# Padding the sample tokens' products to 128 rows, and starting V's products on the rounded half, in a two-layer streaming encoder

## The chip, the cores and the metric

One core of one Trainium2 chip runs the whole step as one program. The metric is the device time of that program in microseconds, the median of several executions. TensorE (PE) multiplies, VectorE (DVE), ScalarE (ACT) and GpSimd (POOL) do the rest, SyncE (SP) issues the weight transfers. PEld is TensorE's loader of stationary operands, which works beside its products.

## The reference

576 tokens (512 of a new stream, 64 of a running one, the "sample") pass two layers of width 1024. Cut to what matters here:

```python
# layer 0: state-space mixer, in chunks; per group of 4 heads
cb     = einsum('btgn,bsgn->btsg', C, B)
y_diag = einsum('btsg,btsgr,bsgrp->btgrp', cb, decay, xdt)
h_new  = h * exp(a_last) + einsum('bsgn,bsgr,bsgrp->bgrpn', B, w_in, xdt)
# layer 1: chunked gating MLP
h = gelu(x @ w_in + b_in); u, v = h[..., :2048], h[..., 2048:]
v = layer_norm(v, ln_g, ln_b)
s = einsum('gts,bnsgc->bntgc', tril(w_s), v_blocks) + b_s
out = (u * s) @ w_out
# after each mixer, and after each squared-ReLU MLP (1024 -> 4096 -> 1024)
x = layer_norm(alpha * x + f(x))
```

## The kernel before, in words

Activations lie with features on the 128 partitions and the 576 tokens along the free axis. Each large product is split: an operand is rounded to a TensorE format ("hi", `wh`, `xh`, `hh`) and the remainder kept ("lo", `wl`, `xl`, `hl`), and hi·hi + hi·lo + lo·hi is summed. A **unit** is one 128x1024 block of weights; `unit` (line 645 in the profile) multiplies it by all tokens in two halves of 288 columns, two banks of PSUM taking turns: 48 products. `products` (lines 631 to 633) does one half alone. Units come in a fixed order through a ring of four buffers; SP loads one when `gemm_done` says that a buffer is free, and POOL (from layer 0's end on) splits it, lines 550 to 553. The order of work on each engine is written out by hand, and semaphores join the engines.

Three places matter.

**The state-space groups** (0 to 452 us, eight of about 50 us). The tokens form four chunks of 128 and one of 64, in `ORDER`: the sample chunk is taken second (`n == 1`). `state_product` (L797), `inter` (L804) and `intra` (L813) are plain float32 products, each issued as two matmuls. For the sample chunk, `state_product` and `intra` contract over 64 partitions, so the trace calls them 64\*128 and 64\*64 where the others are 128\*128 and 128\*64 (rows \* columns of the array). DVE prepares their operands in `operands` (`btok`, `xdt`, `xw`, `dec`; two buffers by `n % 2`).

**The entry into V.** After layer 0's last product, `first_unit(1)` does one half of a gate unit, then the column sums of the layer norm (`deferred_sums`, L663, L665), then the other half; a second gate unit follows. Meanwhile DVE and ACT compute mean and deviation (L1786, L1792, L1856, L1858, L1231, L1233, L1861) and then, tile by tile, the normed input: L1880, L1883 centre it, ACT L1252 rounds it (`xn_hi`), L1253 writes it whole, DVE L1889 takes the remainder (`xn_lo`). `v_first` multiplies the first 512 columns of V for five token tiles `t` (four of 128, `t == 4` of 64), over eight `k`, three parts each (L912, L913, L914), into one bank per token tile; DVE adds the bias (L2059), ACT applies gelu (L1370, `v_gelu`). Three more blocks follow (`v_block`), whose first product on a token tile waits for that tile's gelu.

**The mixing stage** (1050 to 1160 us). For each of 16 tiles `k`, `spatial` multiplies V's normed tile (`vm`, four blocks of 128 tokens, L966, and the 64 sample tokens, L967) by the masked spatial weights, a gate unit between. The rows of `vm` and of the weights that the sample does not use are zero already. DVE's `mix` and `uv_low` (L2121) follow, and `residual_first` (L1690, L1693) frees the banks of the output projection's first units.

Of the kernel before, what the change touches and what calls it, by code (L numbers as in the profile page):

```python
# [11 lines left out]
P = 128  # L12
# [13 lines left out]
Q = 128  # L26
# [238 lines left out]
class Memory:  # L265


    def __init__(self, nc, ctx):
# [275 lines left out]
def pool_program(pool, m, A):  # L544
    S = m.sem

    def split(u, s, arrived):

        pool.wait_ge(m.w_in[s], arrived)
        pool.tensor_tensor(m.tick[:, 1:2], m.tick[:, 0:1], m.tick[:, 0:1], ALU.add)  # L550
        pool.tensor_scalar(m.wh[:, s], m.wraw[:, s], 1.0, 1.0, ALU.mult, ALU.mult).then_inc(S.w_hi, 1)  # L551
        pool.wait_ge(S.w_hi, u + 1)
        pool.tensor_tensor(m.wl[:, s], m.wraw[:, s], m.wh[:, s], ALU.subtract).then_inc(S.w_ready, 1)  # L553

    def split_one(u):
        split(u, u % RING, 16 * (u // RING + 1))

    def run(u0, n):

        with pool.Fori(0, n) as i:  # L560
            for j in range(RING):
                u = u0 + j
                split(4 * i + u, u % RING, 16 * i + 16 * (u // RING + 1))

    def square_b6(n, u0):

        u = u0 + 6
# [24 lines left out]
    pool.affine_select(out=m.causal[:, :], in_=m.causal[:, :], compare_op=ALU.is_ge, fill=0.0, base=0,
                       pattern=[[1, P]], channel_multiplier=-1).then_inc(S.consts, 1)
    pool.wait_ge(S.w_ready, U_POOL)
    for u in range(U_POOL, U_POOL + 2):
        split_one(u)
    run(U_POOL + 2, (U_FFN0 - U_POOL - 2) // RING)
    norm(0, U_FFN0)
    run(U_FFN0 + 4, (U_E - U_FFN0) // RING - 1)
    norm(1, U_E)  # L600
    pool.wait_ge(S.w_ready, U_V + 4)
    pool.wait_ge(S.xn_lo, KT)
    pool.wait_ge(S.early_gelu, EARLY)
    pool.tensor_scalar(m.x4[:, :, :].rearrange("p k (j c) -> p j k c", j=2), m.h2[:, :, 0:KT, TP:T], 1.0, 1.0,
                       ALU.mult, ALU.mult).then_inc(S.x4_ready, 1)
    for u in range(U_V + 4, U_E + 8):
        split_one(u)
    pool.wait_ge(S.ws_in, 16)
    pool.affine_select(out=m.wst[:, :, :], in_=m.wst[:, :, :], compare_op=ALU.is_ge, fill=0.0, base=0,
                       pattern=[[0, 8], [1, BLK]], channel_multiplier=-1).then_inc(S.ws_masked, 1)  # L610
    run(U_E + 8, (U_FFN1 - U_E) // RING - 2)
    norm(2, U_FFN1)
    run(U_FFN1 + 4, (UNITS - U_FFN1) // RING - 1)

    for h in range(2):
        pool.wait_ge(S.end_mr, h + 1)
        for k in range(1, KT, 2):
            pool.wait_ge(S.end_scaled, 4 * h + k // 2 + 1)
            pool.tensor_tensor(m.na[:, k % 4], m.na[:, k % 4], m.mr[:, h], ALU.subtract).then_inc(S.end_centred_pool, 1)
# [4 lines left out]
def tensor_program(pe, m, A):  # L624
# [168 lines left out]

    def state_product(g, n):

        q, k = cols(n)[1], n % 2
        mm(state_out(m, n), m.btok[0:q, k, :], m.xw[0:q, k, :].rearrange("p (h d) -> p h d", d=HD), start=True, stop=True)  # L797

    def inter(g, n):

# [6 lines left out]
    def intra(g, n):  # L807

        q, k = cols(n)[1], n % 2
        yb = m.ps[:, 5 if n == 1 else 6, :]  # L810
        for e in range(HPG):
            j, p = e // 2, e % 2
            last = mm(yb[p * HD:(p + 1) * HD, j * Q:j * Q + q], m.xdt[0:q, k, e * HD:(e + 1) * HD],  # L813
                      m.dec[0:q, k, e, 0:q], start=True, stop=True)
        last.then_inc(S.s_done, 1)

    def first_chunks_out(g):
# [20 lines left out]
    def mean_squares(g):  # L838

        pe.wait_ge(S.sq_lo, g + 1)  # L840
        for h in range(2):
            for j, part in enumerate((m.sq_parts[:, 1], m.sq_parts[:, 0])):
                last = mm(m.ps[:, 6 + h, 0:HT], m.ones_r[:, :], part[:, h * HT:(h + 1) * HT],
                          start=j == 0, stop=j == 1)
        last.then_inc(S.ms_done, 1)
# [56 lines left out]
    first_unit(1, U_E)  # L902
    run_few(U_E + 1, EARLY - 1, m.xh_ext, m.xl_ext, ext_half)

    def v_products(t, kp, kk):

        n = TS if t == 4 else P
        s, k = (U_V + kp) % RING, 2 * kp + kk
        out = m.ps[0:n, V_BANK[t], :]
        x_hi, x_lo = m.hh[:, k, t * P:t * P + n], m.hl[:, k, t * P:t * P + n]  # L910
        w_hi, w_lo = m.wh[:, s, kk * 512:kk * 512 + 512], m.wl[:, s, kk * 512:kk * 512 + 512]
        mm(out, x_hi, w_hi, start=(k == 0), stop=False)  # L912
        mm(out, x_hi, w_lo, start=False, stop=False)  # L913
        return mm(out, x_lo, w_hi, start=False, stop=(k == KT - 1))  # L914

    def v_tail(kp, kk):

# [9 lines left out]
    def v_first():  # L927

        pe.wait_ge(S.d_mean, 2)
        pe.wait_ge(S.d_var, 3)  # L930
        for k in range(KT):
            pe.wait_ge(S.xn_lo, k + 1)
            pe.wait_ge(S.w_ready, U_V + k // 2 + 1)
            for t in (1, 2, 3, 4, 0) if k == 0 else range(NTOK):
                if (k, t) == (0, 0):
                    pe.wait_ge(m.slot_evac[U_E % 2], slot_turn(U_E) + 1)
                last = v_products(t, k // 2, k % 2)
                if t == 4 and k % 2:
                    last.then_inc(S.gemm_done, 1)
                elif t < 4 and k == KT - 1:  # L940
                    last.then_inc(S.v_done, 1)

    def v_block(b):

        for kp in range(4):
            pe.wait_ge(S.w_ready, 4 * b + (U_V + kp + 1))
            for t in range(NTOK):
                if kp == 0:
                    pe.wait_ge(S.v_gelu, 5 * b + (t - 4))
                for kk in range(2):  # L950
# [11 lines left out]
    def spatial(k, j, ws):  # L962

        pe.wait_ge(S.vm_ready, k + 1)
        for t in range(4):
            mm(m.ps[:, 4 + 2 * j, t * BLK:(t + 1) * BLK], m.vm[:, j, t, :], ws, start=True, stop=True)  # L966
        mm(m.ps[:, 5 + 2 * j, 0:TS], m.vm[0:TS, j, 4, :], ws[0:TS, 0:TS], start=True, stop=True).then_inc(S.mix_done, 1)  # L967

    pe.wait_ge(S.v_gelu, 5 * 3 + 1)
    run_few(gate_unit(2), 1, m.hh, m.hl)  # L970
# [465 lines left out]
def vector_program(dve, m, A):  # L1436
# [30 lines left out]
    weight_lo(3)  # L1467
    dve.wait_ge(S.x_lo, KT)
    dve.memset(m.raw[:, :, 0:HALO], 0.0).then_inc(S.raw_zero, 1)


    d = m.dtt
# [37 lines left out]
    def conv(g, j):  # L1510
# [10 lines left out]
            cp(dst, r[:, at:at + HALO]).then_inc(S.ctail_ready, 1)  # L1521
        if j == 0:
            wait(dve, S.silu_ready, 4 * g)
            dve.wait_ge(S.raw_zero, 1)
        ts(a, r[:, 0:CONV], m.cpar[:, j, 0:1], m.cpar[:, j, 4:5], ALU.mult, ALU.add).then_inc(S.conv_tap, 1)
        for k in range(1, 4):
            dve.wait_ge(S.conv_tap, 16 * g + (4 * j + k))
# [66 lines left out]
    def operands(g, n):  # L1594
# [7 lines left out]
        tt(m.cbm[0:q, k, 0:q], b[0:q, 0:q], m.causal[0:q, 0:q], ALU.mult).then_inc(S.cbm_ready, 1)  # L1602
        cp(m.btok[0:q, k, :], b[0:q, P:2 * P])
        xt = b[0:q, 2 * P:4 * P].rearrange("p (h d) -> p h d", d=HD)
        tt(m.xdt[0:q, k, :].rearrange("p (h d) -> p h d", d=HD), xt, spread(m.gdt[0:q, c, :], HD), ALU.mult)
        dve.wait_ge(S.dtw_ready, g + 1)
        tt(m.xw[0:q, k, :].rearrange("p (h d) -> p h d", d=HD), xt, spread(m.dtw[0:q, c, :], HD),
           ALU.mult).then_inc(S.xw_ready, 1)
        dve.wait_ge(S.dec_exp, 5 * g + (n + 1))
        dve.wait_ge(S.cbm_ready, 5 * g + (n + 1))  # L1610
# [160 lines left out]
    def block(u0, kind, n=0):  # L1771

        if kind == "first":
            with dve.Fori(0, 4) as i:
                residual_first(u0, i, 0, x=(m.hh, m.hl))
                residual_first(u0, i, 1, x=(m.hh, m.hl))
        else:
# [363 lines left out]
    for k in range(16):  # L2141
        mix(k)
        if k < 14:
            norm_v(k + 2)
            spatial_bias(k + 2)
        uv_low(k)
        if k in (2, 6):
            rows_scaled(k // 6)
        elif k in (3, 7):
            rows_shifted(k // 7)  # L2150
    block(U_CMOUT, "first")
    dve.wait_ge(S.vrow_out, 16 * 2)
    layer_norm(2, U_CMOUT + 8)
# [141 lines left out]
```

## Time and profile before

| | |
|---|---|
| three runs | 1685.74, 1685.97, 1685.99 us; median 1685.97 |
| profiled execution | 1686.04 us, span 1684.3 us, 31332 instructions |
| PE busy | 1666.2 us (99% of the span), 12242 matmuls |
| PEld, DVE, ACT, POOL busy | 1619.5, 925.8, 526.4, 696.3 us |
| granted TensorE clock, mean | 0.997 |

The span runs from the program's first to its last instruction; the profiled execution's own time is 1.7 us above it. Matmuls are pipelined: one that the profile shows for 0.29 us starts 0.13 us after the one before, so busy time says little of the pace; start times do.

### The profile page before, as it was taken

The numbers are of one execution on the slowest core, as the hardware profiler recorded it, in microseconds if no ns is written. First come the engines' busy times: TensorE is split into PE (matmuls) and PEld (weight loads), VectorE is DVE, ScalarE is ACT, GpSimd is POOL, SyncE is SP. The second block draws the span as 40 slices with busy tenths as digits, with TensorE's granted clock in tenths as the row PEclk, the third lists the DMA queues.
The fourth block names the chain that finished last, engine by engine and source line by source line (L and its number), as shares of the span: only waits on it lengthen the run. The fifth ranks groups of instructions, "written<-read, shape, count | busy, mean of one in ns | idle before, by whom it ended". The sixth has DMA issues, their size and how long they took to land.

```text
span 1684.3 us, 31332 instructions
## 1 busy us (share of the span) xinstructions
PE 1666.2 (99%) x12242; PEld 1619.5 (96%) x12242; DVE 925.8 (55%) x1716; ACT 526.4 (31%) x883; POOL 696.3 (41%) x577
## 2 busy tenths in 40 slices
PE   9999999999999999999999999999999999999996
PEld 9999999999999999999999888999999999999996
DVE  7789999999856441312216724887265431313226
ACT  4555545565214330312202502211024321303105
POOL 0000000000456665555555365554556655555652
PEclk9999999999999999999999999999999999999998
DMA  5223333223222222222222323222222222222222
GB/s 196 77 98 101 101 101 100 89 76 101 84 88 76 83 80 88 78 85 88 77 85 89 121 79 100 82 70 70 82 88 76 79 83 88 77 86 88 77 86 69
DMA packets 44454, 149.16 MB, mean 89 GB/s; under 512 B 5057, under 2 KB 10817, under 8 KB 43073
## 3 DMA queue, kind: packets, MB, share of 16 engines
q1 hardware_dynamic: 37888, 129.98, 23.9%
q10 hardware_dynamic: 6464, 17.74, 3.4%
q8 instruction: 74, 1.21, 0.3%
q14 instruction: 28, 0.22, 0.0%
HBM read 142.55 MB, written 5.15 MB: 88 GB/s over the span
## 4 chain that ended last, share of the span: by engine, by line
PE 97%; DVE 1%; ACT 1%; DMA 0%; issue 0%; ACTq 0%; DVEq 0%
PE ps L645 79%; PE ps L912 2%; PE ps L913 2%; PE ps L914 2%; PE ps L631 2%; PE ps L633 2%; PE ps L632 2%; PE ps L813 1%; PE ps L797 1%; PE ps L804 1%; PE ps L791 1%; PE ps L789 1%; PE ps L966 1%; DMA xr<-x 0%; PE ps L967 0%
## 5 line engine op out<-in xcount | busy, mean ns | idle before, releaser
L645 PE MATMUL ps<-h,wh 128*128 128x288 f32 x2944 | 505.6, 293 | 0.0
L553 POOL TENSOR_TENSOR wl<-wraw,wh 128x1024 fp32r<-128x1024 f32 x184 | 448.1, 2435 | 15.4
L645 PEld LDWEIGHTS ps<-h,wh 128*128 128x128 f32 x2944 | 427.0, 188 | 1.5 <-issue 0.4
L550 POOL TENSOR_TENSOR tick<-tick 128x1 f32<-128x1 f32 x184 | 44.5, 242 | 907.5 <-DMA wraw<-wstream 475.1
L645 PE MATMUL ps<-xh,wh 128*128 128x288 f32 x1888 | 409.2, 298 | 0.6 <-DVE r L1690 0.6
L645 PE MATMUL ps<-xl,wh 128*128 128x288 f32 x1888 | 406.6, 296 | 0.0
L645 PE MATMUL ps<-xh,wl 128*128 128x288 f32 x1888 | 405.9, 296 | 0.0
L645 PE MATMUL ps<-h,wl 128*128 128x288 f32 x1472 | 311.1, 293 | 0.0
L645 PEld LDWEIGHTS ps<-xh,wh 128*128 128x128 f32 x1888 | 304.6, 189 | 2.1 <-issue 2.0
L645 PEld LDWEIGHTS ps<-xh,wl 128*128 128x128 f32 x1888 | 305.6, 189 | 0.0
L645 PEld LDWEIGHTS ps<-xl,wh 128*128 128x128 f32 x1888 | 304.8, 189 | 0.0
L645 PEld LDWEIGHTS ps<-h,wl 128*128 128x128 f32 x1472 | 234.7, 188 | 0.0
L1769 DVE TENSOR_TENSOR r<-ps,r 128x576 f32 (+1 forms) x70 | 53.1, 758 | 308.8 <-PE ps L645 295.8
L551 POOL TENSOR_SCALAR wh<-wraw 128x1024 fp32r<-128x1024 f32 x184 | 198.5, 1079 | 0.0
L1973 DVE SCALAR_TENSOR_TENSOR ta<-mean,cd,ps 128x576 f32<-128x576 f32 x64 | 52.1, 813 | 231.2 <-ACT cd L1321 231.2
L1321 ACT ACTIVATE cd<-ps 128x2 f32<-128x2 f32 x64 | 10.9, 170 | 322.3 <-PE ps L645 322.3
L1323 ACT ACTIVATE rl<-ta,cd 128x576 f32<-128x576 f32 x64 | 49.8, 779 | 117.0 <-DVE ta L1976 117.0
L1528 DVE SCALAR_TENSOR_TENSOR acc<-raw,cpar,acc 128x579 f32<-128x579 f32 x96 | 79.0, 823 | 3.4
L1445 DVE TENSOR_TENSOR wl<-wraw,wh 128x1024 fp32r<-128x1024 f32 x55 | 67.0, 1219 | 1.5 <-ACT wh L1008 0.9
L1008 ACT ACTIVATE wh<-wraw 128x1024 fp32r<-128x1024 f32 x55 | 58.4, 1061 | 21.2 <-DMA wraw<-wstream 20.8
L1199 ACT ACTIVATE sqm<-r 128x576 f32<-128x576 f32 (+1 forms) x24 | 15.0, 627 | 152.1 <-DVE r L1769 136.2
L1993 DVE TENSOR_TENSOR h<-hq,h 128x576 f32 (+1 forms) x64 | 56.3, 880 | 6.4 <-ACT h L1328 6.2
(255 smaller groups left out, 2001.4 us busy)
## 6 DMA issues: line engine op xcount, KB each, us to landing
wraw<-wstream SPq DMA_DIRECT2D x240, 512.0 KB, 3.4
acb<-acum_scratch ACTq DMA_DIRECT2D x8, 1152.0 KB, 6.0
out_y<-r SPq DMA_DIRECT2D x8, 288.0 KB, 2.3
xr<-x ACTq DMA_DIRECT2D x4, 288.0 KB, 6.3
xr<-x SPq DMA_DIRECT2D x4, 288.0 KB, 6.6
hs<-ssm_in ACTq DMA_DIRECT2D x8, 128.0 KB, 6.0
out_ssm_s<-hsn ACTq DMA_DIRECT2D x8, 128.0 KB, 6.0
out_ssm_p<-hp ACTq DMA_DIRECT2D x8, 128.0 KB, 1.9
```

The source lines that it names most:

```text
L550: pool.tensor_tensor(m.tick[:, 1:2], m.tick[:, 0:1], m.tick[:, 0:1], ALU.add)
L551: pool.tensor_scalar(m.wh[:, s], m.wraw[:, s], 1.0, 1.0, ALU.mult, ALU.mult).then_inc(S.w_hi, 1)
L553: pool.tensor_tensor(m.wl[:, s], m.wraw[:, s], m.wh[:, s], ALU.subtract).then_inc(S.w_ready, 1)
L631: mm(out, w_hi, x[0], start=start, stop=False)
L645: last = mm(m.ps[:, 2 * s + h, 0:moving.shape[-1]], part, moving, start=(k, n) == (0, 0), stop=(k, n) == (KT - 1, 2))
L1008: f(m.wh[:, u % RING], m.wraw[:, u % RING], ACT.Copy).then_inc(S.w_hi, 1)
L1323: f(m.rl[:, j], m.ta[:, j], ACT.Relu, bias=m.cd[:, j, 1:2], scale=-1.0).then_inc(S.rl_ready, 1)
L1445: tt(m.wl[:, s], m.wraw[:, s], m.wh[:, s], ALU.subtract).then_inc(S.w_ready, 1)
L1528: stt(a, r[:, k:k + CONV], m.cpar[:, j, k:k + 1], a, ALU.mult, ALU.add).then_inc(S.conv_tap, 1)
L1769: tt(r, bank_pair(m, s), r, ALU.add).then_inc(m.slot_evac[s], 1)
L1973: stt(halves(ta), m.mean[:, :, :], m.cd[:, j, 0:1], bank_pair(m, u % 2), ALU.mult, ALU.subtract).then_inc(m.slot_evac[u % 2], 1)
L1993: tt(one(m.hl, k), m.hq[:, j], one(m.hh, k), ALU.subtract).then_inc(S.hid_lo, 1)
```

## The change

It gives the sample chunk buffers of its own (`xdt1`, `xw1`), zeroed once at the start, and lets all products of the sample in `state_product`, `intra` and `spatial` contract over 128 partitions, the upper 64 of which hold zeros on at least one side. `mean_squares`, `v_first` and two of four steps of `v_block` get another order of products; `v_first` needs only `xn_hi` for its first two parts. POOL waits in the layer norm ahead of V, and one residual tile moves ahead of `uv_low(15)`.

```diff
+        self.xdt1 = put("xdt1", [P, HPG * HD], offset=l0 + 14 * T * 4 + 20 * Q)
+        self.xw1 = put("xw1", [P, HPG * HD], offset=l0 + 14 * T * 4 + 28 * Q)
+def chunk_x(m, n):
+    return (m.xdt1, m.xw1) if n == 1 else (m.xdt[:, n % 2], m.xw[:, n % 2])
# pool: norm(n, u0)
+        if n == 1:
+            pool.wait_ge(S.sum2_ready, 10 * n + 10)
         split_one(u0 + 2)
+        if n == 1:
+            pool.wait_ge(S.d_var, 2 * n + 2)
         split_one(u0 + 3)
# tensor: state_product, intra, mean_squares
-        mm(state_out(m, n), m.btok[0:q, k, :], m.xw[0:q, k, :]...
+        mm(state_out(m, n), m.btok[:, n % 2, :], xw[:, :]...
-            last = mm(yb[...], m.xdt[0:q, k, e * HD:(e + 1) * HD], m.dec[0:q, k, e, 0:q], start=True, stop=True)
+            last = mm(yb[...], xdt[:, e * HD:(e + 1) * HD], m.dec[:, k, e, 0:q], start=True, stop=True)
-        for h in range(2):
-            for j, part in enumerate((m.sq_parts[:, 1], m.sq_parts[:, 0])):
+        for j, part in enumerate((m.sq_parts[:, 1], m.sq_parts[:, 0])):
+            for h in range(2):
# tensor: v_first
-            pe.wait_ge(S.xn_lo, k + 1)
+            pe.wait_ge(S.xn_hi, k + 1)
             pe.wait_ge(S.w_ready, U_V + k // 2 + 1)
+            for part in range(3):
+                if part == 2:
+                    pe.wait_ge(S.xn_lo, k + 1)
+                for t in (1, 2, 3, 4, 0) if k == 0 else range(NTOK):
+                    last = v_part(t, k // 2, k % 2, part)
# tensor: v_block, steps kp = 1 and 2: products of two token tiles in turn
+            if kp in (1, 2):
+                v_pair(0, kp)
+                v_pair(2, kp)
# tensor: spatial
-        mm(m.ps[:, 5 + 2 * j, 0:TS], m.vm[0:TS, j, 4, :], ws[0:TS, 0:TS], ...
+        mm(m.ps[:, 5 + 2 * j, 0:TS], m.vm[:, j, 4, :], ws[:, 0:TS], ...
# vector: start
+    dve.memset(m.xdt1[:, :], 0.0).then_inc(S.raw_zero, 1)
+    dve.memset(m.xw1[:, :], 0.0).then_inc(S.raw_zero, 1)
+    dve.memset(m.btok[TS:P, 1, :], 0.0).then_inc(S.raw_zero, 1)
+    dve.memset(m.dec[TS:P, 1, :, 0:TS], 0.0).then_inc(S.raw_zero, 1)
+    dve.wait_ge(S.raw_zero, 5)
# vector: end of the mixing stage
+        if k == 15:
+            residual_first(U_CMOUT, 0, 0, x=(m.hh, m.hl))
         uv_low(k)
+    residual_first(U_CMOUT, 0, 1, x=(m.hh, m.hl))
```

On PE, the start of `v_first` (`k == 0`, token tiles in the order 1, 2, 3, 4, 0; the number ahead of x512 is the token count). Before:

```order
L912 MATMUL ps<-wh,h_51 128x512 [waits xn_lo,w_ready,d_var,d_mean]
L913 MATMUL ps<-wl,h_51 128x512
L914 MATMUL ps<-wh,h_51 128x512
...
L912 MATMUL ps<-wh,h_51 64x512
L913 MATMUL ps<-wl,h_51 64x512
L914 MATMUL ps<-wh,h_51 64x512
L912 MATMUL ps<-wh,h_51 128x512 [waits slot_evac1]
```

and now:

```order
L922 MATMUL ps<-wh,h_51 128x512 [waits xn_hi,w_ready,d_var,d_mean]
L922 MATMUL ps<-wh,h_51 128x512 x2
L922 MATMUL ps<-wh,h_51 64x512
L922 MATMUL ps<-wh,h_51 128x512 [waits slot_evac1]
L922 MATMUL ps<-wl,h_51 128x512 x3
L922 MATMUL ps<-wl,h_51 64x512
L922 MATMUL ps<-wl,h_51 128x512
L922 MATMUL ps<-wh,h_51 128x512 [waits xn_lo]
```

The wait for the bank of tile 0 (`slot_evac1`) moved from the thirteenth product to the fifth, the wait for `xn_lo` from the first to the eleventh, and the tile of 64 tokens is visited three times for each `k` in place of once.

On POOL, the weights of V's first two units in the layer norm ahead of V (after the square L571, now L578). Before:

```order
L571 TENSOR_TENSOR sqm<-r 128x288 [waits sum2_ready,slot_evac1]
L550 TENSOR_TENSOR tick<-tick 128x1 [waits w_in3]
L551 TENSOR_SCALAR wh<-wraw 128x1024
L553 TENSOR_TENSOR wl<-wraw,wh 128x1024 [waits w_hi]
L550 TENSOR_TENSOR tick<-tick 128x1 [waits w_in0]
```

and now:

```order
L578 TENSOR_TENSOR sqm<-r 128x288 [waits sum2_ready,slot_evac1]
L557 TENSOR_TENSOR tick<-tick 128x1 [waits w_in3,sum2_ready]
L558 TENSOR_SCALAR wh<-wraw 128x1024
L560 TENSOR_TENSOR wl<-wraw,wh 128x1024 [waits w_hi]
L557 TENSOR_TENSOR tick<-tick 128x1 [waits w_in0,d_var]
```

Each of the two splits now waits for a result of DVE besides its transfer.

## Rows read from the trace of the kernel before

**Rows 1.** Page, parts 1 and 2: busy time; granted clock in 40 slices

```profile
PE 1666.2 (99%) x12242; PEld 1619.5 (96%) x12242; DVE 925.8 (55%) x1716; ACT 526.4 (31%) x883; POOL 696.3 (41%) x577
...
PEclk9999999999999999999999999999999999999998
```

**Rows 2.** Timeline of PEld, state-space group and mixing stage: start, length, [idle before]

```profile
161.25 0.29 PEld L797 LDWEIGHTS ps<-xw,btok 64*128 64x128 f32 x2 [0.33 <-issue]
161.88 0.52 PEld L804 LDWEIGHTS ps<-act,hs 128*128 128x128 f32 x4 [0.33 <-issue]
...
163.05 0.31 PEld L813 LDWEIGHTS ps<-dec,xdt 64*64 64x64 f32 x8 [0.17 <-issue]
...
1090.41 0.29 PEld L967 LDWEIGHTS ps<-wst,vm 64*128 64x128 f32 x2
```

**Rows 3.** Timeline of PE, one spatial step of the mixing stage

```profile
1089.43 1.05 PE L966 MATMUL ps<-wst,vm 128*128 128x128 f32 x8
...
1091.40 0.43 PE L645 MATMUL ps<-h,wl 128*128 128x288 f32 x2
```

**Rows 4.** Timeline of PE, a state-space group: chunks 0 and 1, then chunk 4

```profile
160.73 1.22 PE L797 MATMUL ps<-xw,btok 128*128 128x256 f32 x4
...
163.43 0.49 PE L789 MATMUL ps<-act 128*128 128x128 f32 x2
...
187.77 0.59 PE L797 MATMUL ps<-xw,btok 128*128 128x256 f32 x2
```

**Rows 5.** Timeline of PE, the sums and the entry into V

```profile
925.17 0.65 PE L665 MATMUL ps<-s,ones 128*128 128x288 f32 x2
926.22 0.75 PE L663 MATMUL ps<-s,ones 128*128 128x288 f32 x2 [0.40 <-DVE s L1786]
...
936.66 0.43 PE L645 MATMUL ps<-xh,wl 128*128 128x288 f32 x2
938.24 0.47 PE L912 MATMUL ps<-wh,h 128*128 128x512 f32 x1 [1.15 <-DVE h L1889]
```

**Rows 6.** Timelines of POOL, DVE and ACT ahead of V

```profile
923.40 2.45 POOL L553 TENSOR_TENSOR wl<-wraw,wh 128x1024 fp32r<-128x1024 f32 x1
...
923.54 2.63 DVE L1786 TENSOR_TENSOR s<-s,r 128x288 f32<-128x288 f32 x1
...
933.16 0.76 DVE L1861 TENSOR_TENSOR mr<-mean,rstd 128x576 f32<-128x576 f32 x1 [2.92 <-ACT rstd L1233]
...
937.90 0.81 DVE L1868 SCALAR_TENSOR_TENSOR ta<-mean,cd,ps 128x576 f32<-128x576 f32 x1
...
935.49 0.87 ACT L1252 ACTIVATE h<-r,pv 128x576 fp32r<-128x576 f32 x1 [2.37 <-DVE r L1883]
```

**Rows 7.** Timelines of PE and ACT, the end of V's first block

```profile
961.66 0.40 PE L912 MATMUL ps<-wh,h 128*64 128x512 f32 x1
...
962.35 0.39 PE L912 MATMUL ps<-wh,h 128*128 128x512 f32 x1
...
965.78 0.39 PE L912 MATMUL ps<-wh,h 128*128 128x512 f32 x1
...
964.15 1.22 ACT L1370 ACTIVATE v<-ps 128x512 f32 x2 [6.66 <-DVE ps L2059]
```

**Rows 8.** Timeline of PE, the output projection's third unit

```profile
1169.96 0.51 PE L645 MATMUL ps<-xh,wh 128*128 128x288 f32 x2 [0.58 <-DVE r L1690]
```

**Rows 9.** Windows, PE alone: two banks in turn; one bank

```profile
840.00:880.00 40.00, 40.00 (x310) 1.00 0.27 85
504.50:518.00 13.50, 13.50 (x103) 1.00 0.25 81
```

**Rows 10.** Timeline of DVE: at the start, and chunk 4's operands

```profile
34.81 0.24 DVE L1521 COPY ctail<-raw 128x3 f32<-128x3 f32 x2 [1.10 <-ACT raw L1052]
...
185.67 0.68 DVE L1612 TENSOR_TENSOR dec<-dec,cbm 128x512 f32<-128x512 f32 x1
```

**Rows 11.** Windows, the end of the span: PE, PEld, DVE, ACT, POOL, clock

```profile
1668.00:1676.00 8.00, 2.68 (x12) 1.55 (x10) 4.93 (x10) 6.82 (x14) 2.28 (x3) 0.78 0.21 76
```

More of the change, by code:

```diff
@@ L794, in state_product @@
     def state_product(g, n):
-        q, k = cols(n)[1], n % 2
-        mm(state_out(m, n), m.btok[0:q, k, :], m.xw[0:q, k, :].rearrange("p (h d) -> p h d", d=HD), start=True, stop=True)
+        xw = chunk_x(m, n)[1]
+        mm(state_out(m, n), m.btok[:, n % 2, :], xw[:, :].rearrange("p (h d) -> p h d", d=HD), start=True, stop=True)
     def inter(g, n):
@@ L809, in intra @@
         q, k = cols(n)[1], n % 2
+        xdt = chunk_x(m, n)[0]
         yb = m.ps[:, 5 if n == 1 else 6, :]
@@ L812, in intra @@
             j, p = e // 2, e % 2
-            last = mm(yb[p * HD:(p + 1) * HD, j * Q:j * Q + q], m.xdt[0:q, k, e * HD:(e + 1) * HD],
-                      m.dec[0:q, k, e, 0:q], start=True, stop=True)
+            last = mm(yb[p * HD:(p + 1) * HD, j * Q:j * Q + q], xdt[:, e * HD:(e + 1) * HD],
+                      m.dec[:, k, e, 0:q], start=True, stop=True)
         last.then_inc(S.s_done, 1)
@@ L903, in tensor_program, with v_part, v_products, v_pair @@
     run_few(U_E + 1, EARLY - 1, m.xh_ext, m.xl_ext, ext_half)
-    def v_products(t, kp, kk):
+    def v_part(t, kp, kk, part):
         n = TS if t == 4 else P
         s, k = (U_V + kp) % RING, 2 * kp + kk
[L909 to L914, printed above, removed]
+        x, w = ((m.hh, m.wh), (m.hh, m.wl), (m.hl, m.wh))[part]
+        return mm(m.ps[0:n, V_BANK[t], :], x[:, k, t * P:t * P + n], w[:, s, kk * 512:kk * 512 + 512],
+                  start=(k, part) == (0, 0), stop=(k, part) == (KT - 1, 2))
+    def v_products(t, kp, kk):
+        for part in range(3):
+            last = v_part(t, kp, kk, part)
+        return last
+    def v_pair(t, kp):
+        for kk in range(2):
+            for part in range(3):
+                v_part(t, kp, kk, part)
+                v_part(t + 1, kp, kk, part)
     def v_tail(kp, kk):
@@ L931, in v_first @@
         for k in range(KT):
-            pe.wait_ge(S.xn_lo, k + 1)
+            pe.wait_ge(S.xn_hi, k + 1)
             pe.wait_ge(S.w_ready, U_V + k // 2 + 1)
[L934 to L941, printed above, removed]
+            for part in range(3):
+                if part == 2:
+                    pe.wait_ge(S.xn_lo, k + 1)
+                for t in (1, 2, 3, 4, 0) if k == 0 else range(NTOK):
+                    if (k, part, t) == (0, 0, 0):
+                        pe.wait_ge(m.slot_evac[U_E % 2], slot_turn(U_E) + 1)
+                    last = v_part(t, k // 2, k % 2, part)
+                    if part == 2 and t == 4 and k % 2:
+                        last.then_inc(S.gemm_done, 1)
+                    elif part == 2 and t < 4 and k == KT - 1:
+                        last.then_inc(S.v_done, 1)
     def v_block(b):
@@ L946, in v_block @@
             pe.wait_ge(S.w_ready, 4 * b + (U_V + kp + 1))
-            for t in range(NTOK):
+            if kp in (1, 2):
+                v_pair(0, kp)
+                v_pair(2, kp)
+            for t in ((4,) if kp in (1, 2) else range(NTOK)):
                 if kp == 0:
@@ L966, in spatial @@
             mm(m.ps[:, 4 + 2 * j, t * BLK:(t + 1) * BLK], m.vm[:, j, t, :], ws, start=True, stop=True)
-        mm(m.ps[:, 5 + 2 * j, 0:TS], m.vm[0:TS, j, 4, :], ws[0:TS, 0:TS], start=True, stop=True).then_inc(S.mix_done, 1)
+        mm(m.ps[:, 5 + 2 * j, 0:TS], m.vm[:, j, 4, :], ws[:, 0:TS], start=True, stop=True).then_inc(S.mix_done, 1)
     pe.wait_ge(S.v_gelu, 5 * 3 + 1)
@@ L1604, in operands @@
         xt = b[0:q, 2 * P:4 * P].rearrange("p (h d) -> p h d", d=HD)
-        tt(m.xdt[0:q, k, :].rearrange("p (h d) -> p h d", d=HD), xt, spread(m.gdt[0:q, c, :], HD), ALU.mult)
+        xdt, xw = chunk_x(m, n)
+        tt(xdt[0:q, :].rearrange("p (h d) -> p h d", d=HD), xt, spread(m.gdt[0:q, c, :], HD), ALU.mult)
         dve.wait_ge(S.dtw_ready, g + 1)
-        tt(m.xw[0:q, k, :].rearrange("p (h d) -> p h d", d=HD), xt, spread(m.dtw[0:q, c, :], HD),
+        tt(xw[0:q, :].rearrange("p (h d) -> p h d", d=HD), xt, spread(m.dtw[0:q, c, :], HD),
            ALU.mult).then_inc(S.xw_ready, 1)
@@ L1773, in block @@
         if kind == "first":
-            with dve.Fori(0, 4) as i:
+            with dve.Fori(1, 4) as i:
                 residual_first(u0, i, 0, x=(m.hh, m.hl))
```

1 line of the change is left out of this document (removed).

## Prediction, made before the result

> **What bounds the kernel now.** I read the page first. TensorE is busy for 99% of the span and its granted clock dips only in the last of 40 slices [rows 1]; so only what changes TensorE's pace, or one of its few waits, can change the time. Busy time does not show the pace, since products overlap, so I read the timeline of PE by start times, and beside it the timeline of its loader, where an idle time in brackets means that the next stationary operand could not be fetched ahead. Three kinds of lost time stand there, and the change touches each. First, wherever a product contracts over 64 partitions the loader stops: 0.33 us ahead of the sample's state product, 0.33 behind it, 0.17 ahead of its `intra`, and in the mixing stage the load for L967 starts only with the product itself [rows 2]. Second, TensorE waits twice around V: for DVE's column sum and for the first normed tile [rows 5]. Third, it waits once in the output projection, for a bank [rows 8].
>
> **The spatial products.** From the first L966 to the second pair of products of the next unit, 1089.43 to 1091.40, is 1.97 us [rows 3]. It holds eight products of 128 columns, the sample's two, and four of the unit. The eight last 1.05; at 0.28 for one, they follow each other at (1.05 - 0.28) / 7 = 0.11. A unit's products follow at 40 / 308 = 0.130 (two of the 310 are cut by the window's edges) [rows 9]. If the sample's two, now 128 rows high, cost 0.11 like their neighbours, the stretch is 10 x 0.11 + 4 x 0.13 = 1.63. Saved: 0.34, for 16 steps 5.4 us. Could 64 columns go at half of 0.11? The four loads of L804, whose products also have 64 columns under 128 rows, take 0.52 at 0.19 for one, so 0.11 apart [rows 2]: the load sets the pace, and I take 0.11. At half, 0.1 more for each step, 1.6 in all; that is the upper bound. The lower one is nothing, if loads stay exposed.
>
> A rule of the Trainium skill speaks for that lower end. The page "TensorE: Matmul & The Clock Gate", Part 3 on packing small matmuls, says that a weight load overlaps matmuls in flight only when its row group differs; by it a product of full height behind one of full height would gain nothing here. The eight L966 products contradict it: they have one row group and go at 0.11 although load (0.19) and product (0.28) would take 0.47 one after the other [rows 2, 3].
>
> **The state-space groups.** Chunks 0 and 1 take 2.70 us from L797 to the next chunk's L789, 160.73 to 163.43 [rows 4]. The four matmuls of L797 last until L804's load at 161.88: 1.15 [rows 2]; at twice 0.11 for 256 columns they would take 0.88, saved 0.27. L804's first product starts into the same empty loader: 0.05 by the loads' pace. The sample's `intra` loses its idle 0.17. Together 0.48 for a group, 3.8 us for eight; by the loads' 0.33 + 0.33 + 0.17 it could be 6.6, and nothing at the other end. DVE writes the same elements as before.
>
> **The entry into V.** DVE's addition L1786 needs 2.63 us because it starts 0.14 behind POOL's subtraction and ends 0.3 behind its end; DVE's work on twice the columns takes 0.76 to 0.81 [rows 6]. With POOL held until the sums are done, both remaining sums end by 923.54 + 2 x 0.8 = 925.1, ahead of 925.65 when PE wants them (two products of 0.24 behind 925.17). Its wait goes: 0.40 of idle, 0.10 of the longer restart, and some of what the modelled end hides; I take 0.6 [rows 5]. Then PE is at V at 936.92 - 0.6 = 936.3 (936.66 and two products), where it now starts at 938.24 [rows 5].
>
> Does the rounded tile come by then? L1252 ended at 936.36 [rows 6]. The chain ahead of it shifts by 0.6 at least, and by 1.8 more if another operation of DVE had stood behind POOL as long as L1786 did. But POOL's second split now starts when `d_var` is there, so its 2.45 us fall on L1861; I take 1.0. So the tile is ready at 935.4, and 1.32 of wait and 0.07 of restart (0.47 against 0.40) go. Two waits come instead:
>
> - The fifth product wants the bank that L1868 frees. That ended at 938.71 [rows 6], now 937.7; PE is there at 936.3 + 4 x 0.23 = 937.2. Lost: 0.5, between 0 and 0.9.
> - The last products of all token tiles now stand together at the block's end. Tile 0's stood at 962.35 + 2 x 0.23 = 962.81, and its gelu ended at 964.15 + 0.6 = 964.76, 1.95 later; the next block began at 965.78, 1.0 behind that [rows 7]. Now tile 0's last product starts five products, 1.13, ahead of the end, and the gelu comes 0.8 behind it. Lost: 0.8. Behind it are the other tiles, which PE reaches 1.36 apart, more than ACT's 0.6 for each.
>
> Net of V: 0.6 + 1.39 - 0.5 - 0.8 = 0.7, between -0.4 and 1.9.
>
> **The small ones.** The unit that waits for L1690 starts 0.58 late and 0.08 slow (0.51 against 0.43) [rows 5, 8]; with the bank freed ahead of `uv_low(15)` this goes: 0.7. Turning between banks: where products stay in one bank they follow at 13.5 / 101 = 0.133, where they alternate at 0.130 [rows 9]. The 264 products of `v_first` and of two of four steps in three blocks would gain 0 to 0.9 (alternating units also use a stationary operand twice, the change does not): I take 0.3. The clearing at the start, 896 columns at 0.76 / 576 or 1.2 us of DVE, is put at nothing: DVE idles 1.10 ahead of 34.81 [rows 10], and TensorE waits for nothing of its there; without that cover it costs 1.2.
>
> **Sum.** 5.4 + 3.8 + 0.7 + 0.7 + 0.3 = 10.9 us. The profiled execution took 1686.04, the median is 1685.97, so the sum holds for both: 1675.1 us.
>
> **Rivals.**
>
> - *Switches drain in V too.* The 64 tokens of tile 4 are visited three times for each `k`, not once: 16 more visits, 32 more switches between 128 and 64 columns. Priced like the switch of rows, about 0.09 (a third of the 0.27), that is 2.9 back: 1678.0. Against it: the visit now takes 962.35 - 961.66 = 0.69 for three products, where the five tiles' mean is (965.78 - 962.35) / 5 = 0.69 [rows 7]. The Trainium skill's page "TensorEngine Tiling (Array Packing)", Key Properties, says that any change of tiling mode drains the engine, which would make this rival true; the row does not bear it out for these products.
> - *DVE holds the groups.* Chunk 4's operands are ready at 186.35, PE takes them at 187.77, 1.4 later [rows 4, 10]. If DVE did not follow PE, 0.48 a group would eat that in three groups, and five would give 2.4 back: 1677.5. Against it: DVE's steps wait for PE's own `s1_done` and `s_done`, so they move along.
> - *The loads stay exposed* behind products of full height as behind those of half: 9.2 of the sum goes, 1684.3, no measurable change. Against it: the pace of L966 [rows 3]. This is what the first rule of the Trainium skill above would make of the change.
> - *The clock falls.* The new waits, 0.5 and 0.8, are TensorE's only new idle times. At the span's end, once products had ceased, the granted clock went to half: mean 0.78 in that stretch [rows 11]. At 1.2 GHz each V product would cost some 0.22 more; from 50 of them, 11 us of V's work at full pace, the gain is eaten, and a whole block of 112 makes 1700. Against it: the wait of 1.15 and that of 0.40 left the clock at full [rows 1, 5].
>
> **Chances.** 0.80 for the forecast, whose own range, from V's bounds, the half pace and the waits, is 1672.3 to 1677.4; 0.06 for the drains in V, 0.05 for DVE, 0.05 for exposed loads, 0.04 for the clock. A range of 1672.8 to 1679.0 leaves out the last two and the forecast's lower edge. Faster by over 0.2% (3.4 us, about what a measurement of this kernel can tell from no change) are the first three: 0.91; within it 0.05; slower 0.04.
>
> **What would show it.** In the profile after: L967's two products (now L995) at 0.11, the loader's idle times ahead of the sample's L797, L804 and L813 gone; L1786 near 0.4 us; V starting within 0.3 us of the last gate product, a wait of about 0.5 us for DVE's bank at the fifth product, and one of some 0.8 us for gelu at the second block's start; no wait for L1690. The prediction is wrong if the stretch of 1.97 us stays above 1.8, if V's waits add up to more than the 2 us they replace, or if a new wait stands in the groups.

## The result, and the profile after

The changed kernel takes 1677.35 us (median of 5 runs, 1677.25 to 1677.74) against 1685.97 (5 runs): 8.6 us less, ratio 0.9949, 95% interval 0.9938 to 0.9960. The forecast was 1675.1, the range 1672.8 to 1679.0. The profiled execution took 1677.39 us. 2.3 us of the forecast gain are missing, and the profile says where.

The page shows as little as before: fewer busy microseconds of PE, the same share, the same clock.

```profile
PE 1657.4 (99%) x12242; PEld 1619.5 (97%) x12242; DVE 915.7 (55%) x1720; ACT 526.4 (31%) x883; POOL 697.9 (42%) x577
...
PEclk9999999999999999999999999999999999999998
```

Both kernels issue 12242 matmuls, so I set the start of the n-th of one trace beside the n-th of the other. Where the difference grows, the change gains; where it shrinks, it loses:

| place | before, us | after, us | ahead by |
|---|---|---|---|
| last state-space group | 440.04 | 435.97 | 4.07 |
| behind the last group's units | 500.14 | 497.31 | 2.83 |
| ahead of the deferred sums | 923.90 | 921.11 | 2.79 |
| end of the gate units | 936.66 | 933.23 | 3.43 |
| V, behind its first products | 940.62 | 936.67 | 3.95 |
| V, end of the first block | 965.33 | 961.59 | 3.74 |
| V's second block | 968.08 | 965.28 | 2.80 |
| first spatial products | 1055.86 | 1053.07 | 2.79 |
| output projection, first units | 1164.16 | 1156.03 | 8.13 |
| behind the waiting unit | 1170.30 | 1161.35 | 8.95 |
| last matmul | 1670.27 | 1661.37 | 8.90 |

The two row paddings did what was forecast. In the mixing stage (PE, then PEld, start, length) the sample's two products, now L995, take their place in the row without a gap:

```profile
1084.97 1.05 PE L994 MATMUL ps<-wst,vm 128*128 128x128 f32 x8
1085.86 0.33 PE L995 MATMUL ps<-wst,vm 128*128 128x64 f32 x2
1086.00 0.76 PE L656 MATMUL ps<-h,wh 128*128 128x288 f32 x4
1086.60 0.43 PE L656 MATMUL ps<-h,wl 128*128 128x288 f32 x2
...
1084.83 1.00 PEld L994 LDWEIGHTS ps<-wst,vm 128*128 128x128 f32 x8
1085.75 0.30 PEld L995 LDWEIGHTS ps<-wst,vm 128*128 128x128 f32 x2
```

The loader fetches for L995 0.11 ahead of its product, where in [rows 2] the two began together; the ten products take 1.03 us in all. The stretch of [rows 3], before 1.97, lasts 1086.60 - 1084.97 = 1.63, as forecast. In a group (chunks 0 and 1, to be set beside [rows 4] and the loader's gaps of [rows 2]) the loader's timeline marks no idle time in front of a load any more:

```profile
159.82 1.02 PE L808 MATMUL ps<-xw,btok 128*128 128x256 f32 x4
160.68 0.56 PE L815 MATMUL ps<-act,hs 128*128 128x64 f32 x4
161.17 0.89 PE L825 MATMUL ps<-dec,xdt 128*64 128x128 f32 x16
161.99 0.49 PE L800 MATMUL ps<-act 128*128 128x128 f32 x2
...
159.69 0.75 PEld L808 LDWEIGHTS ps<-xw,btok 128*128 128x128 f32 x4
160.47 0.63 PEld L815 LDWEIGHTS ps<-act,hs 128*128 128x128 f32 x4
161.16 0.75 PEld L825 LDWEIGHTS ps<-dec,xdt 128*64 128x64 f32 x16
```

From L808 to L800 it is 161.99 - 159.82 = 2.17 us, before 2.70.

At V the old waits of [rows 5] are gone, and two new ones stand in their place: for the bank of tile 0 at the fifth product, for tile 0's gelu at the next block's start (the waits of PE; then the timelines of PE, POOL, DVE and ACT).

```profile
PE ps L922 <- ACT v L1398: 0.7, 1, 0.7
PE ps L922 <- DVE ta L1901: 0.6, 1, 0.6
```

```profile
933.23 0.43 PE L656 MATMUL ps<-xh,wl 128*128 128x288 f32 x2
933.49 1.08 PE L922 MATMUL ps<-wh,h 128*128 128x512 f32 x4
935.19 0.49 PE L922 MATMUL ps<-wh,h 128*128 128x512 f32 x1 [0.61 <-DVE ta L1901]
935.52 1.32 PE L922 MATMUL ps<-wl,h 128*128 128x512 f32 x5
...
962.88 0.50 PE L922 MATMUL ps<-wh,h 128*128 128x512 f32 x1 [0.67 <-ACT v L1398]
963.22 0.39 PE L922 MATMUL ps<-wl,h 128*128 128x512 f32 x1
...
921.31 0.19 POOL L557 TENSOR_TENSOR tick<-tick 128x1 f32<-128x1 f32 x1 [3.86 <-DVE s L1825]
...
920.41 0.45 DVE L1819 TENSOR_TENSOR s<-s,r 128x288 f32<-128x288 f32 x1
...
934.33 0.81 DVE L1901 SCALAR_TENSOR_TENSOR ta<-mean,cd,ps 128x576 f32<-128x576 f32 x1
...
931.92 0.87 ACT L1280 ACTIVATE h<-r,pv 128x576 fp32r<-128x576 f32 x1 [3.07 <-DVE r L1916]
```

DVE's addition (L1819, in [rows 6] L1786) fell from 2.63 to 0.45 us once POOL was held. The rounded tile stands at 931.92 + 0.87 = 932.79, 0.7 ahead of V's first product. The output projection's third unit, which waited 0.58 in [rows 8], starts without a wait:

```profile
1161.09 0.43 PE L656 MATMUL ps<-xh,wh 128*128 128x288 f32 x2
```

The loss that the forecast did not have shows in the chain of waits (start, length, what). Behind the last group come 384 unit products, the same instructions in both kernels. First the kernel before, then the changed one:

```profile
451.68 49.92 PE ps L645 x384
```

```profile
447.60 51.19 PE ps L656 x384
```

49.92 / 384 = 130.0 ns for one before, 51.19 / 384 = 133.3 after: 1.27 us. Read start by start, the fast row alternates 128 and 132 ns; the slow one repeats 131, 131, 132, 140. The engine waits for nothing in either.

### The profile page after: what moved, and what is told of

Its sections match the earlier page's. It is cut to its first block, busy times and chain, and to the rows that moved or that the text cites. A ratio compares the mean times of both kernels' runs of the same rounds, so it can differ in the third digit from the quotient of the medians.

```text
span 1675.7 us, 31321 instructions
## 1 busy us (share of the span) xinstructions
PE 1657.4 (99%) x12242; PEld 1619.5 (97%) x12242; DVE 915.7 (55%) x1720; ACT 526.4 (31%) x883; POOL 697.9 (42%) x577
## 4 chain that ended last, share of the span: by engine, by line
PE 98%; DVE 1%; ACT 1%; DMA 0%; issue 0%; ACTq 0%; DVEq 0%
PE ps L656 80%; PE ps L922 5%; PE ps L642 2%; PE ps L643 2%; PE ps L644 2%; PE ps L825 1%; PE ps L808 1%; PE ps L994 1%; PE ps L802 1%; PE ps L800 1%; PE ps L815 1%; DMA xr<-x 0%; PE ps L944 0%; PE ps L945 0%; PE ps L855 0%; PE ps L676 0%
## 5 line engine op out<-in xcount | busy, mean ns | idle before, releaser
L922 PE MATMUL ps<-wh,h 128*128 128x512 f32 x272 | 77.5, 391 | 1.3 <-ACT v L1398 0.7
L922 PEld LDWEIGHTS ps<-wh,h 128*128 128x128 f32 x272 | 50.2, 185 | 14.3 <-ACT v L1398 1.2
```

The lines of the kernel that those rows point to most:

```text
L922: return mm(m.ps[0:n, V_BANK[t], :], x[:, k, t * P:t * P + n], w[:, s, kk * 512:kk * 512 + 512], start=(k, part) == (0, 0), stop=(k, part) ...
```

## Experiments

**1. The order of the four sums.** Among other things the change turned about the loops of `mean_squares`, four products just ahead of those 384.

```diff
-        for j, part in enumerate((m.sq_parts[:, 1], m.sq_parts[:, 0])):
-            for h in range(2):
+        for h in range(2):
+            for j, part in enumerate((m.sq_parts[:, 1], m.sq_parts[:, 0])):
```

> The changed kernel with the four mean-square products in the order of before: half outside, part inside, so that each bank is written twice running. In the changed kernel the 384 unit products from 447.4 us on follow each other at 133.3 ns, in the kernel before at 130.0. Theory A, the order of these four products decides into which pace the products behind them fall: 130.0 in that stretch, 384 x 3.3 ns = 1.28 us less, 1676.1 us. Theory B, the pace comes from the earlier schedule (TensorE gets there 4 us earlier): the stretch stays at 133.3, 1677.35 us.

1676.06 us (1675.96 to 1676.11, 4 runs). And the reverse, the new order put into the kernel before:

> The kernel before with only the order of the mean-square products changed (part outside, half inside, banks in turn). Theory A: the 384 products behind the last group fall to 133.3 ns, 1.28 us more, 1687.25 us. Theory B: they stay at 130.0, 1685.97 us.

1687.24 us (1687.06 to 1687.74, 10 runs). The chain of waits of the first, then of the second:

```profile
447.48 49.92 PE ps L656 x384
```

```profile
451.48 51.19 PE ps L645 x384
```

Theory A holds both ways, to 0.05 us: the order of four products, worth nothing by itself, sets the pace of the 384 behind them. The totals alone would not show the second: the interval of its ratio, 0.9998 to 1.0018, leaves room for no change. The stretch of 384 products does.

**2. V's two new waits.**

```diff
+    def v_order(k):
+        if k == 0:
+            return ([(part, t) for part in range(2) for t in (1, 2, 3, 4)] + [(0, 0), (1, 0)]
+                    + [(2, t) for t in (1, 2, 3, 4, 0)])
+        if k < 4:
+            return [(part, t) for part in range(3) for t in range(NTOK)]
+        return [(part, t) for t in range(NTOK) for part in range(3)]
-            for part in range(3):
-                for t in (1, 2, 3, 4, 0) if k == 0 else range(NTOK):
+            for part, t in v_order(k):
```

> The changed kernel with another order in V's first block: for k = 0 both parts of the rounded tile for token tiles 1 to 4 ahead of tile 0, and from k = 4 on tile by tile, so that tile 0's last product stands twelve ahead of the block's end. Theory A, the two waits are worth what the trace shows: the wait for the bank (0.77 us) and its slow restart (0.10) go, the wait for gelu (0.84) and its restart (0.11) go, some 0.1 of visits to the tile of 64 tokens goes: 1.9 us less, 1675.4 us. Theory B, the waits only move, to the normed tiles of k = 1 to 3 or to the split weights: 1677.35 us, with waits for these in their place.

1675.43 us (1675.31 to 1675.47, 4 runs), 1.92 less. PE now passes both places without idling:

```profile
933.47 1.08 PE L922 MATMUL ps<-wh,h 128*128 128x512 f32 x4
934.39 1.08 PE L922 MATMUL ps<-wl,h 128*128 128x512 f32 x4
935.32 0.39 PE L922 MATMUL ps<-wh,h 128*128 128x512 f32 x1
```

Tile 0's bank is free at 934.33 + 0.81 = 935.14 in the changed kernel; its product now comes at 935.32. The waits were a matter of order alone, and nothing took their place.

**3. Rows: 64 again, and 96.**

```diff
-        mm(m.ps[:, 5 + 2 * j, 0:TS], m.vm[:, j, 4, :], ws[:, 0:TS], ...
+        mm(m.ps[:, 5 + 2 * j, 0:TS], m.vm[0:TS, j, 4, :], ws[0:TS, 0:TS], ...
```

`state_product` and `intra` likewise; in the second run the sample's rows are `0:96` in all three.

> The changed kernel with the sample's products back at 64 rows, in the mixing stage and in the state-space groups; all else as changed (zeros still written, buffers apart). Theory A, the whole gain of the two stages is that of the row counts: 16 x 0.334 = 5.3 us and 8 x 0.52 = 4.2 us come back, 1686.8 us. Theory B, part of the groups' gain comes from the separate buffers or other reordering: less comes back, 1683 to 1686 us, with a group longer by under 0.4 us.

1686.87 us (1686.75 to 1686.98, 10 runs): all comes back, 9.5 us. So the two stages gain by the row count alone. All the rest of the change together comes out 0.9 us above the kernel before by the medians (ratio 1.0004, 0.9995 to 1.0014, which no change would fit as well). By the starts the 384 products lose 1.3 there, the program's start 0.15 and what stands behind the last matmul 0.3, and the output projection's bank gives 0.8 back.

> The changed kernel with the sample's products over 96 rows in place of 128, in the mixing stage and the groups. Theory A, any height other than that of the neighbours empties the loader: as with 64 rows, 1686.8 us. Theory B, only what fits a half-height tile (64 rows) is another mode, and 96 rows run as full height: 1677.35 us, the same pace of 0.11 us as the neighbours.

1677.44 us (1677.27 to 1677.57, 4 runs). The sample's rows of 64 and of 96 (PE):

```profile
1090.85 1.05 PE L995 MATMUL ps<-wst,vm 128*128 128x128 f32 x8
1091.84 0.43 PE L996 MATMUL ps<-wst,vm 64*128 64x64 f32 x2
1092.20 0.79 PE L656 MATMUL ps<-h,wh 128*128 128x288 f32 x4
```

```profile
1084.96 1.05 PE L995 MATMUL ps<-wst,vm 128*128 128x128 f32 x8
1085.85 0.33 PE L996 MATMUL ps<-wst,vm 96*128 96x64 f32 x2
1085.99 0.76 PE L656 MATMUL ps<-h,wh 128*128 128x288 f32 x4
```

1.35 us from the first spatial product to the unit with 64 rows, 1.03 with 96 and with 128. Theory B: 96 rows run like full height, though the trace calls them 96\*128. The page "TensorEngine Tiling (Array Packing)" of the Trainium skill lists array modes of 128, 64 and 32 rows and none of 96 (Tiling Modes), and the traces agree.

**4. Three small parts undone**: POOL's two waits, the residual tile ahead of `uv_low(15)`, the banks in turn in V's later blocks.

```diff
-        if n == 1:
-            pool.wait_ge(S.sum2_ready, 10 * n + 10)
-        if n == 1:
-            pool.wait_ge(S.d_var, 2 * n + 2)
-        if k == 15:
-            residual_first(U_CMOUT, 0, 0, x=(m.hh, m.hl))
+    residual_first(U_CMOUT, 0, 0, x=(m.hh, m.hl))
-            if kp in (1, 2):
-                v_pair(0, kp)
-                v_pair(2, kp)
-            for t in ((4,) if kp in (1, 2) else range(NTOK)):
+            for t in range(NTOK):
```

> The changed kernel without three of its small parts, which stand in stages apart: POOL's two waits ahead of V, the residual tile ahead of uv_low(15), and the turning between banks in V's three later blocks. Theory A, each is worth what the two traces show at its place: the sums' wait of TensorE comes back (0.67), and the wait for the output projection's bank (0.82); the banks cost nothing: 1677.35 + 1.49 = 1678.8 us. Theory B, without POOL's waits the rounded tile comes late as well, and V's first product waits for it, by up to 2 us: 1679 to 1681 us, but the bank of tile 0 is then waited for by less.

1679.36 us (1679.34 to 1679.47, 5 runs): 2.0 more, not 1.5. DVE's addition, then PE at the sums, V and the output projection:

```profile
920.65 2.61 DVE L1812 TENSOR_TENSOR s<-s,r 128x288 f32<-128x288 f32 x1
...
923.31 0.75 PE L670 MATMUL ps<-s,ones 128*128 128x288 f32 x2 [0.45 <-DVE s L1812]
...
934.07 1.08 PE L918 MATMUL ps<-wh,h 128*128 128x512 f32 x4
935.84 0.50 PE L918 MATMUL ps<-wh,h 128*128 128x512 f32 x1 [0.69 <-DVE ta L1894]
...
1162.95 0.50 PE L652 MATMUL ps<-xh,wh 128*128 128x288 f32 x2 [1.07 <-DVE r L1716]
```

Set beside the changed kernel, the sums lose 0.75 us (PE, 0.17 ahead from the start, is 0.58 behind after them), with DVE's addition at 2.61 again, V's three later blocks nothing (0.62 behind at 974.99 and at 1038.64), the projection 1.31. So the moved residual tile saves 1.31 in the changed kernel, while the wait that it removes cost 0.82 in the kernel before. The traces show where the other 0.49 comes from. From the first spatial product of the last step but one to the place of the projection's third unit TensorE takes 1169.22 - 1159.92 = 9.30 us in the kernel before and 1161.72 - 1153.08 = 8.64 here, 0.66 less; DVE frees the bank 1169.81 - 1159.92 = 9.89 and 1162.80 - 1153.08 = 9.72 behind that product, only 0.17 less. With the paddings TensorE is there sooner, and DVE is not. V's first product did not wait for its tile without POOL's waits either, so theory B falls, and what these waits gain is the sums' 0.7.

**5. Can the fast pace be had elsewhere?** In the mixing stage the gate units run at 133.3 in both kernels. A first run gave eleven of the twelve in the loop another order.

```diff
+ORDERS = {2: [(n, h) for n in range(3) for h in range(2)],
+    3: [(n, h) for h in range(2) for n in range(3)], 4: [(n, h) for n in range(3) for h in (1, 0)],
+    5: [(0, 0), (0, 1), (1, 1), (1, 0), (2, 0), (2, 1)], 6: [(0, 0), (1, 0), (0, 1), (1, 1), (2, 0), (2, 1)], ...
-            for n, (part, x) in enumerate(((w_hi, xh), (w_hi, xl), (w_lo, xh))):
-                for h in range(2):
+            for n, h in order(k):
```

Unit `n` of the loop takes `ORDERS[n]` for its first six products (2 is the old order); units 10 to 13 use some of these orders further on or throughout.

> The changed kernel with another order of products in eleven of the twelve gate units between the spatial products (each unit sums the same products): the first six with one bank three times running, with the second half first, with the halves turned about in the middle, with pairs in one bank, and some orders throughout. Theory A, a unit's pace is set by the order of its first products: some of these units run at 130.0 ns (a unit 0.16 us shorter), up to 1.8 us in all, 1675.6 us. Theory B, the pace is not set by the order at a unit's start: all that keep the order behind the first six stay at 133.3, 1677.4 us.

1677.0 us (one run). A step, spatial products and unit, lasts from one first L1018 to the next:

```profile
1077.28 1.05 PE L1018 MATMUL ps<-wst,vm 128*128 128x128 f32 x8
1084.77 1.05 PE L1018 MATMUL ps<-wst,vm 128*128 128x128 f32 x8
1092.14 1.05 PE L1018 MATMUL ps<-wst,vm 128*128 128x128 f32 x8
1099.65 1.05 PE L1018 MATMUL ps<-wst,vm 128*128 128x128 f32 x8
```

Units 5 to 7: 7.49, 7.37, 7.51. Only order 6 switched its unit to 130; of the others three gained 0.02 to 0.05. So an order at a unit's start can switch it, and most of those tried do not. It is the order of the sums in the kernel before: two products into one bank, two into the other. I put these pairs at the start of all 14 gate units, with the orders of experiments 1 and 2.

```diff
+    PAIRED = [(0, 0), (1, 0), (0, 1), (1, 1), (2, 0), (2, 1)]
+            for n, h in PAIRED if paired and k == 0 else IN_TURN:
```

> The changed kernel with the mean-square products in the order of before, V's first block in the order of e3_v_order, and the pairs that switched one gate unit to 130 ns (two products into one bank, two into the other, at the unit's start) at the start of all 14 gate units and of the output projection's ninth unit. Theory A, the pairs switch each of them: 1.28 + 1.92 + 14 x 0.16 + 288 x 0.0033 = 6.4 us less, 1671.0 us. Theory B, the one unit switched by chance of its place: 1.28 + 1.92 + about 0.2, 1674.0 us.

1673.21 us (1673.11 to 1673.41, 4 runs), ratio to the kernel before 0.9923 (0.9906 to 0.9939): faster than both kernels, between the theories, since every second gate unit of the loop switched (steps of 7.36 and 7.50 us in turn) and the output projection's unit did not. Is it the pair of banks, which alternates too?

> The kernel of e8_enter, in which the pairs at the start switched every second gate unit to 130.0 ns (those in one pair of banks) and left the others at 133.3. Here the six others in the loop have each another place or order: the halves turned about, the pairs at k = 1, at k = 0 and 1, three products in each bank at k = 1, the pairs at k = 3, the halves turned about throughout. Theory A, what counts is where in the pattern of four the pairs fall: at least one of the six runs at 130.0, a unit 0.16 us shorter, 1672.2 to 1673.1 us. Theory B, the pair of banks decides: none does, 1673.2 us.

1673.64 us (1673.58 to 1673.71, 4 runs), slower than e8_enter. None of the six others switched, and three of the even units (6, 8 and 12), whose pairs and banks were as in e8_enter, fell back. The steps of units 5 to 8:

```profile
1073.89 1.05 PE L1020 MATMUL ps<-wst,vm 128*128 128x128 f32 x8
1081.40 1.05 PE L1020 MATMUL ps<-wst,vm 128*128 128x128 f32 x8
1088.88 1.05 PE L1020 MATMUL ps<-wst,vm 128*128 128x128 f32 x8
1096.37 1.05 PE L1020 MATMUL ps<-wst,vm 128*128 128x128 f32 x8
1103.86 1.05 PE L1020 MATMUL ps<-wst,vm 128*128 128x128 f32 x8
```

7.51, 7.48, 7.49 and 7.49: the second and the fourth were 7.36 in e8_enter. So the banks alone do not decide (theory B falls), and theory A's prediction failed as well. As only the units ahead of those three had another order, what a unit does depends on the order ahead of it too; on what of it, no run shows.

**6. Where the rows of x begin.** Units that take x follow each other irregularly at 133.8 to 134.1 ns.

```diff
-        self.xh_ext = put("xh", [P, KT, TX], F32R)
+        self.xh_ext = put("xh", [P, KT, 592], F32R)[:, :, 0:TX]
-        self.xh = self.xh_ext[:, :, 0:T]
+        self.xh = put("xh0", [P, KT, T], F32R, offset=x0)       # xl alike
```

Two small tiles (`cbm`, `vst`) get other places with it, and all that lies behind x, the hidden tiles too, begins 896 bytes later.

> The changed kernel with the two parts of x laid out anew: rows of 592 elements (2368 bytes) in place of 578 (2312) where the two extra columns are used, and of 576 (2304) elsewhere; the same instructions. About 5650 unit products take x, and in the changed kernel they follow each other at 133.8 to 134.1 ns with an irregular pattern; those that take the hidden tiles (rows of 2304 bytes) go at 130.0 in a pattern of two or at 133.3 in a pattern of four. Theory A, the irregular pace comes from where the rows begin: the products of x fall into one of the two regular patterns, 0.5 to 3.8 ns less each, 2.9 to 21.5 us less, 1655.9 to 1674.5 us. Theory B, it comes from the columns or the order: 1677.35 us, pace unchanged.

1684.72 us (1684.59 to 1684.84, 10 runs), 7.4 slower. In the groups the products of x did become regular, at 133.1 on average, and TensorE came to the 384 products at 445.74, 1.86 earlier than the changed kernel. But the products with 290 columns stayed irregular, and the long rows behind them, at 130.0 in the changed kernel, now all came out at 133.3. Windows of PE there, the changed kernel and this one:

```profile
820.00:880.00 60.00, 60.00 (x464) 1.00 0.26 88
```

```profile
820.00:880.00 60.00, 60.00 (x452) 1.00 0.27 87
```

So moving the rows made the pace of x in the groups regular, and not the faster of the two. Why the long rows changed is open: their rows are still 2304 bytes long, but begin elsewhere, and other products went ahead of them. With the pairs at the start of every such unit on top:

> The kernel of e8_enter with x laid out as in e7_row_pitch and the pairs at the start of every unit of two halves of 288 columns. Some 7600 products then have regular rows. Theory A, pairs always lead to 130.0 ns behind regular rows: some 1661 us. Theory B, pairs switch the pace either way, by the state in which they find it: about half of the units at 130.0 and half at 133.3, from 1682.8 us with none at 130.0 some 12.5 us less, 1670 us.

1680.33 us (1680.08 to 1680.49, 6 runs), far from both theories and near the 1682.8 of no unit switched. In a group one unit in six switched; the long rows behind the 290 columns stayed at 133.3. The pairs do not always lead to 130, nor in half of the cases.

## Why the prediction was right, and where it was not

By its own terms, with what the table and the runs give:

| term | forecast | measured |
|---|---|---|
| spatial products | 5.4 | 8.13 - 2.79 = 5.34 |
| state-space groups | 3.8 | 8 x 0.53 = 4.2; 4.07 ahead at the end of the last |
| V entry, net | 0.7 | 0.0 |
| bank in the output projection | 0.7 | 8.95 - 8.13 = 0.82 |
| banks in turn | 0.3 | 0.0 |
| clearing at the start | 0 | -0.11, within the 4.07 |
| the 384 products | not seen | -1.3 |
| from the last matmul's start to the span's end | not seen | 14.01 - 14.29 = -0.28 |

The time came out 0.05 inside the forecast's own range (1672.3 to 1677.4), and that is in part luck: the range allowed for V, for 64 columns at half pace and for the waits, and not for the two lines "not seen", which lost 1.6 us. Two sums of the prediction are rounded wrongly, without weight: 0.27 + 0.05 + 0.17 is 0.49, and 13.5 / 101 is 0.134.

**The paddings.** The mechanism was right: the loader's stalls were the price of 64 rows between neighbours of 128, and experiment 3 gives all of it back. A group gained 2.70 - 2.17 = 0.53 where 0.48 was forecast. The rival of exposed loads is out. So is, as far as it concerns these products, the rule of "TensorE: Matmul & The Clock Gate", Part 3, of the Trainium skill: L994 and L995 have full height one behind the other, and their loads overlap. DVE followed: no wait stands in the groups. Drains in V did not cost 2.9: over the first block, with two more visits to tile 4 for each `k`, TensorE lost 3.95 - 3.74 = 0.21. The rule of the Trainium skill's page "TensorEngine Tiling (Array Packing)", Key Properties, that a change of mode drains the engine, fits the change of rows here and not that of columns.

**V.** The steps were right, and the sum was a matter of sizes. The column sums gained 3.43 - 2.79 = 0.64 (forecast 0.6). V starts 938.24 - 933.49 = 4.75 earlier, 1.32 more than the 3.43 that TensorE was ahead, and without the slow restart of 0.08 (forecast together 1.39). The fifth product comes 1.01 behind the fourth (933.49 + 3 x 0.23) and the next 0.33 behind it, where 0.23 is the pace: 0.88 lost (forecast 0.5, of 0 to 0.9), since the bank came free 0.2 later than I had it, and the restart was left out. A first product of the next block would have been due at 962.04; it comes at 962.88, and the next 0.11 late: 0.95 (forecast 0.8). The order between costs 3.95 - 3.74 = 0.21. Together 0.64 + 1.40 - 0.88 - 0.95 - 0.21 = 0.0, within the forecast's -0.4 to 1.9. Experiment 2 shows that 1.9 us were there to be had with the same early start. The clock did not fall: around the two new waits, in the windows 933 to 937 and 960 to 966, the granted clock was 1.00.

**What failed** first is the term for banks in turn. It read [rows 9] as two prices, 0.130 for alternating banks and 0.133 for one bank, and credited the moved products of V with the difference. In V's three later blocks this gave nothing. And 0.130 is not the price of alternating banks: the 384 products alternate in both kernels, at 130.0 and at 133.3. The prediction passed over `mean_squares`, whose loops are turned about, as worth nothing, and did not ask what its four products do to those behind them: 1.3 us. Of the 2.25 us between the forecast gain and the measured one, that is 1.28, V 0.7, the banks 0.3 and the tail (from the last matmul on) 0.28; groups and output projection give back 0.4. In the tail DVE starts L1980 0.33 behind the end of ACT's L1310, where it stood 0.03 behind in the kernel before. All the runs made from the changed kernel have this tail, 14.25 to 14.33 us, those of experiments 3 and 4 too, so neither the row counts nor the three small parts make it; no run tells what does.

The term for the clearing failed too, though it is small. DVE no longer idles ahead of L1554, which starts at 34.96, 0.15 later than its like in [rows 10]; and TensorE, which the prediction let wait for nothing of DVE's there, now does. The first product of a unit needs the bank that DVE's addition L1514 (before, L1481) reads. Before, that addition ended at 19.56, 1.27 ahead of the product. Behind the clearing it ends at 20.76, and the product starts 0.15 after it. The first pair of the unit on PE, the kernel before, then the changed one:

```profile
20.83 0.43 PE L645 MATMUL ps<-xh,wh 128*128 128x288 f32 x2
```

```profile
20.91 0.50 PE L656 MATMUL ps<-xh,wh 128*128 128x288 f32 x2
```

The first product now comes 0.16 behind the one ahead of it and the second 0.21 behind the first, where both were 0.13 before: 0.11 lost. In the run with 64 rows TensorE came there 0.17 earlier, and the product again started 0.15 behind the end of DVE's addition, so the wait is for DVE.

Open is what state sets the two paces; shown is that the order of a few products switches it, that another layout of the rows changes it, and that it lasts over hundreds of products.

## What to carry to other kernels

A product of half height between products of full height stalled TensorE for 0.33 us a step of the mixing stage; give it zero rows up to 128 (96 do as well), where its operands can hold zeros. When a stage starts earlier, ask what its end now waits for: V's early start was lost to the order of its first and last few products, and an order that puts the tile with the late bank later, and finishes tile by tile, kept nearly all of it (1.95 of 2.04 us). And read the pace of the same instructions in both traces, not only the waits: a row without any wait can be 2.5% slower because of four products ahead of it.

## What was not expected of the hardware

Rows of identical float32-rounded products of 288 columns run at 130.0 ns (128 and 132 in turn) or at 133.3 (131, 131, 132, 140), with no wait in either, the granted clock full. The state outlasts unit boundaries: 384 products in 49.92 or 51.19 us. With x in rows of 2312 bytes the pattern is irregular, 133.9 ns in the groups; in rows of 2304, with all that lies behind x moved by 896 bytes, it is the pattern of four, 133.1. And a product over 96 rows kept the pace of 128.
